# A hybrid decoder layer on eight cores: a reordered stick-breaking loop, paired row matmuls, and other queue positions and weight slots

## The diff under test

The gated scores run as pairs: for each sub-block the r = 0 and the r = 1 matmul stand next to each other, four matmuls behind each of the last four steps of key group 4 (none in group 5). `gla_outputs` runs its four full-array matmuls first, then the four 64-row ones, r = 0 and r = 1 side by side. In the loop, `values(d-2)` follows `scores(d)`, then `turned(d-1)`, then all five memory steps; one more `values` stands behind the loop. `osum1` moves from bank 2 to bank 0, behind `mixT0`. All four `gg` pieces are converted ahead of the logarithm. The high parts of `mq1` and `mv1` are all ACT's. DVE's list behind the loop gets another order, and ACT's conversions there move with it. There are 27 raw slots in place of 25; pieces `mo0` 0 to `gu3` 2 get other predecessors, the high slots keep theirs.

```diff
-EXT = [(KEYS_DONE, 6, 4), (FIRST["wo0"], 4, 2), (FIRST["mo0"], 6, 4)]
+EXT = [(KEYS_DONE, 6, 4), (FIRST["wo0"], 6, 2), (FIRST["mq0"], 2, 0), (FIRST["mo0"], 4, 4)]
...
-RAW_AT = [0 + 4 * s for s in range(9)] + [120, 124, 92, 192, 104, 108] + [68 + 4 * s for s in range(4)] + [148 + 4 * s for s in range(6)]
+RAW_AT = [0 + 4 * s for s in range(9)] + [120, 124, 92, 192, 104, 108] + [68 + 4 * s for s in range(4)] + [144, 188] + [148 + 4 * s for s in range(6)]
...
-RAW_SLOT = slots(9, [(a, r) for a, r, _ in EXT], {13: WO0, 14: WO0})
+RAW_SLOT = slots(9, [(a, r) for a, r, _ in EXT], {13: WO0, 14: WO0, 19: MO, 20: MO})
...
-            hi.append("dve" if name == "mv0" and j < 2 or name in ("vs", "mq1", "mv1") and j >= 2 else "act")
+            hi.append("dve" if name == "mv0" and j < 2 or name == "vs" and j >= 2 else "act")
...
-GROUPS += [("o0", 1), ("o1", 5), ("osum0", 2), ("osum1", 2)]
+GROUPS += [("o0", 1), ("o1", 5), ("osum0", 2)]
...
-GROUPS += [("mixT0", 0), ("wo0", 2), ("wo1", 3), ("x2T0", 0), ...
+GROUPS += [("mixT0", 0), ("osum1", 0), ("wo0", 2), ("wo1", 3), ("x2T0", 0), ...
```

PE, the gated part and the loop:

```diff
 def gla_scores(a, b):
     for n in range(a, b):
-        r, pr, sub = n // (2 * NSUB), n // NSUB % 2, n % NSUB
+        pr, sub = n // NSUB, n % NSUB
...
-        ins = pe.matmul(bank(f"ga{r}")[:, c], kx[rows, pr, sub, :], qx[rows, 0, pr, sub * SUB:(sub + 1) * SUB], ...
+        for r in range(2):
+            rows = slice(64 * r, 64 * r + 64)
+            ins = pe.matmul(bank(f"ga{r}")[:, c], kx[rows, pr, sub, :], qx[rows, 0, pr, sub * SUB:(sub + 1) * SUB], ...
 def gla_outputs():
...
-        for pr in range(2):
-            pe.matmul(dst, at_sb[:, r, pr, :], vgo[:, h * GDV:(h + 1) * GDV], ...
-            ins = pe.matmul(dst, qx[rows, 1, pr, :], state[rows, pr, :], ...
+    for pr in range(2):
+        for r in range(2):
+            pe.matmul(dst(r, pr), at_sb[:, r, pr, :], vgo[:, h * GDV:(h + 1) * GDV], ...
+    for pr in range(2):
+        for r in range(2):
+            ins = pe.matmul(dst(r, pr), qx[rows, 1, pr, :], state[rows, pr, :], ...
 for g in range(3, 8):
     for k in range(KT):
         key_group(g, [k])
-        if (g, k // 4) in ((4, 1), (5, 0)):
-            n = (g - 4) * KT + k - 4
-            gla_scores(2 * n, 2 * n + 2)
+        if g == 4 and k in (4, 5, 6, 7):
+            gla_scores(2 * (k - 4), 2 * (k - 4) + 2)
...
 for d in range(UNITS // 2):
     scores(d)
-    more_memory(3 if d else 7)
+    if d > 1:
+        values(d - 2)
     if d:
         turned(d - 1)
-        more_memory(2)
-        values(d - 1)
+    more_memory(5 if d else 7)
+values(UNITS // 2 - 2)
 output_sums(0)
```

ACT (first block) and DVE (second block):

```diff
-            high("gg", 2, 1)
+            high("gg", 2)
             st.settle()
             act.activation(gt[:], gt[:], ACT.Ln, bias=1.0).then_inc(log_ready, 1)
-            high("gg", 3)
...
-            high("mq0", 0, 1)
+            high("mq0")
...
             turned_high("x2", 0)
-            high("mq0", 1)
+            high("mq1", 0, 2)
...
             turned_high("x2", 1)
-            high("mq1", 0, 2)
+            high("mq1", 2)
             act.wait_ge(x2_ss, 1)
             inverse_root(r2, x2ln, x2s[:, 2:3], 1.0 / D, r2_ready)
-            high("mv1", 0, 2)
+            high("mv1")
```

```diff
+            low("mq0", 0, 1)
             dve.wait_ge(xres_landed, 16)
             residual("wo0", 0)
-            low("mq0", 0, 1)
+            low("mq0", 1, 2)
             turned_scaled("x2", 0)
+            low("mq0", 3)
+            residual("wo1", 1)
             turned_low("x2", 0)
-            residual("wo1", 1)
-            low("mq0", 1, 1)
             turned_scaled("x2", 1)
+            low("mq1", 0, 1)
+            turned_low("x2", 1)
             dve.wait_ge(x2_sq, 2)
             dve.tensor_tensor(x2s[:, 2:3], x2s[:, 0:1], x2s[:, 1:2], ALU.add).then_inc(x2_ss, 1)
-            turned_low("x2", 1)
-            low("mq0", 2)
-            low("mq1")
-            low("mv1", 0, 2)
+            low("mq1", 1)
             dve.wait_ge(r2_ready, 1)
             st.mark(dve.tensor_tensor(r2sq, r2, r2, ALU.mult))
-            for n in range(2):
-                wait_full(dve, f"mq{n}")
-                dve.tensor_copy(q_sb[:, n * HALF:(n + 1) * HALF], bank(f"mq{n}")).then_inc(freed(f"mq{n}"), 1)
-            low("mv1", 2, 1)
+            query_half(0)
+            low("mv1", 0, 3)
+            query_half(1)
+            low("mv1", 3)
             dve.wait_ge(q_sq, 4)
```

More of the change, by code:

```diff
@@ L100 @@
 KEYS_DONE = FIRST["ks"] + 3
-EXT = [(KEYS_DONE, 6, 4), (FIRST["wo0"], 4, 2), (FIRST["mo0"], 6, 4)]
+EXT = [(KEYS_DONE, 6, 4), (FIRST["wo0"], 6, 2), (FIRST["mq0"], 2, 0), (FIRST["mo0"], 4, 4)]
 WO0, WO = range(FIRST["wo0"], FIRST["wo0"] + 4), range(FIRST["wo0"], FIRST["wo1"] + 4)
-RAW_AT = [0 + 4 * s for s in range(9)] + [120, 124, 92, 192, 104, 108] + [68 + 4 * s for s in range(4)] + [148 + 4 * s for s in range(6)]
+MO = range(FIRST["mo0"], FIRST["mo1"] + 4)
+RAW_AT = [0 + 4 * s for s in range(9)] + [120, 124, 92, 192, 104, 108] + [68 + 4 * s for s in range(4)] + [144, 188] + [148 + 4 * s for s in range(6)]
 HI_AT = [36 + 4 * s for s in range(8)] + [128, 200.125, 96, 100] + [84, 88] + [96, 100, 132, 136]
-RAW_SLOT = slots(9, [(a, r) for a, r, _ in EXT], {13: WO0, 14: WO0})
+RAW_SLOT = slots(9, [(a, r) for a, r, _ in EXT], {13: WO0, 14: WO0, 19: MO, 20: MO})
 HI_SLOT = slots(8, [(a, h) for a, _, h in EXT], {10: WO, 11: WO})
@@ L140 @@
 GROUPS += [(f"z{u}", (2, 0)[u % 2]) for u in range(UNITS)] + [(f"aT{u}", 3 + u % 2) for u in range(UNITS)]
-GROUPS += [("o0", 1), ("o1", 5), ("osum0", 2), ("osum1", 2)]
+GROUPS += [("o0", 1), ("o1", 5), ("osum0", 2)]
 GROUPS += [(f"mem{g}", 6 + g % 2) for g in range(6)]
-GROUPS += [("mixT0", 0), ("wo0", 2), ("wo1", 3), ("x2T0", 0), ("kh0", 6), ("kh1", 7), ("kh2", 4), ("kh3", 5),
+GROUPS += [("mixT0", 0), ("osum1", 0), ("wo0", 2), ("wo1", 3), ("x2T0", 0), ("kh0", 6), ("kh1", 7), ("kh2", 4), ("kh3", 5),
            ("x2T1", 1), ("mq0", 2), ("mq1", 3), ("qT0", 6), ("mem6", 4), ("qT1", 7), ("sc0", 0), ("sc1", 1), ("mem7", 5),
@@ L679, in gla_scores @@
                 for n in range(a, b):
-                    r, pr, sub = n // (2 * NSUB), n // NSUB % 2, n % NSUB
+                    pr, sub = n // NSUB, n % NSUB
                     if n == 0:
                         pe.wait_ge(gm_ready, 1)
[L683 to L689, removed]
+                        wait_bank(pe, "ga0")
+                        wait_bank(pe, "ga1")
+                    c = slice(pr * P + sub * SUB, pr * P + (sub + 1) * SUB)
+                    for r in range(2):
+                        rows = slice(64 * r, 64 * r + 64)
+                        ins = pe.matmul(bank(f"ga{r}")[:, c], kx[rows, pr, sub, :], qx[rows, 0, pr, sub * SUB:(sub + 1) * SUB], start=True,
+                                        stop=True)
+                        if n == 2 * NSUB - 1:
+                            ins.then_inc(full(f"ga{r}"), 1)
             def gla_outputs():
@@ L695, in gla_outputs, with dst @@
                 wait_evacuated(pe, "vg")
[L696 to L699, removed]
-                    for pr in range(2):
-                        h = 2 * pr + r
[L702 to L705, removed]
+                wait_bank(pe, "go0")
+                wait_bank(pe, "go1")
+                def dst(r, pr):
+                    return bank(f"go{r}")[:, pr * GDV:(pr + 1) * GDV]
+                for pr in range(2):
+                    for r in range(2):
+                        h = 2 * pr + r
+                        pe.matmul(dst(r, pr), at_sb[:, r, pr, :], vgo[:, h * GDV:(h + 1) * GDV], start=pr == 0, stop=False, skip_group_check=True)
+                for pr in range(2):
+                    for r in range(2):
+                        rows = slice(64 * r, 64 * r + 64)
+                        ins = pe.matmul(dst(r, pr), qx[rows, 1, pr, :], state[rows, pr, :], start=False, stop=True, skip_group_check=True)
+                        if pr == 1:
+                            ins.then_inc(full(f"go{r}"), 1)
             for g in range(3, 8):
@@ L1531, in residual, with query_half @@
                 dve.tensor_tensor(xres[:, c], xres[:, c], bank(group), ALU.add).then_inc(freed(group), 1)
+            def query_half(n):
+                wait_full(dve, f"mq{n}")
+                dve.tensor_copy(q_sb[:, n * HALF:(n + 1) * HALF], bank(f"mq{n}")).then_inc(freed(f"mq{n}"), 1)
+            low("mq0", 0, 1)
             dve.wait_ge(xres_landed, 16)
             residual("wo0", 0)
-            low("mq0", 0, 1)
+            low("mq0", 1, 2)
             turned_scaled("x2", 0)
+            low("mq0", 3)
+            residual("wo1", 1)
             turned_low("x2", 0)
-            residual("wo1", 1)
-            low("mq0", 1, 1)
             turned_scaled("x2", 1)
+            low("mq1", 0, 1)
+            turned_low("x2", 1)
             dve.wait_ge(x2_sq, 2)
             dve.tensor_tensor(x2s[:, 2:3], x2s[:, 0:1], x2s[:, 1:2], ALU.add).then_inc(x2_ss, 1)
-            turned_low("x2", 1)
-            low("mq0", 2)
```

(12 more changed lines are left out.)

## The program it belongs to

```python
def stick_breaking_attention(q, k, v):      # 8 heads of 64
    ...
        z = jnp.einsum('bhqd,bhkd->bhqk', q_blk, k_blk).astype(jnp.float32) * scale
        log_beta = jax.nn.log_sigmoid(z)
        log_1m = jnp.where(strict, jax.nn.log_sigmoid(-z), 0.0)
        rev = lax.cumsum(log_1m, axis=3, reverse=True)
        A = jnp.where(strict, jnp.exp(log_beta + rev - log_1m), 0.0)
        outs.append(jnp.einsum('bhqk,bhkd->bhqd', A, v_blk))

def reference(x, mem, ...):
        h = rms_norm(x, mix_norm_w[l])
        x = x + parallel_mixer(h, ...)      # gated linear attention and stick-breaking heads, then w_out
        h = rms_norm(x, xattn_norm_w[l])
        mem_n = rms_norm(mem, mem_norm_w[l])
        x = x + memory_cross_attention(h, mem_n, ...)   # 4 heads of 256, 256 memory tokens
        h = rms_norm(x, ffn_norm_w[l])
        x = x + swiglu(h, w_gate_up[l], w_down[l])
```

## The kernel as it stood

| | us |
|---|---|
| median of 3 runs | 403.81 (403.57 to 403.85) |
| the profiled execution | 403.99 |
| its span (slowest core, first to last instruction) | 402.0 |
| PE busy | 389.8 (97%) |
| DVE busy | 270.4 (67%) |
| ACT busy | 253.6 (63%) |
| spans of the eight cores | 399.6 to 402.0 |
| share of the span in the chain that ended last | PE 80%, DMA 6%, SP's queue 5%, DVE 4%, ACT 3% |

### Its profile

One profiled execution on the slowest core, in us unless ns is written; L12 is line 12 of the kernel. 1 busy time (PEld: TensorE's weight loads), 2 busy tenths in 40 slices (PEclk: granted clock), 3 DMA queues, 4 the chain that ended last, 5 costly groups with the idle time before them and its releaser, 6 DMA issues.

```text
span 402.0 us, 5729 instructions; the slowest of 8 cores (399.6 to 402.0 us)
## 1 busy us (share of the span) xinstructions
PE 389.8 (97%) x2096; PEld 321.0 (80%) x2096; DVE 270.4 (67%) x343; ACT 253.6 (63%) x400; POOL 2.4 (1%) x15
## 2 busy tenths in 40 slices
PE   7998998999999999999999998998999999999996
PEld 7997876888999797777676776877888888888885
DVE  1666137853822554626999964599488999999874
ACT  4557696577721305026688899576586998777771
POOL 2000000000000000000000000000000000000000
PEclk9999999999999999999999999999999999999999
DMA  7996936366833050048943315999459999999961
GB/s 205 287 327 196 286 126 185 130 208 181 238 106 124 35 155 3 2 157 249 317 169 104 106 54 164 307 337 339 142 195 291 335 342 345 320 311 339 342 232 52
DMA packets 24282, 83.86 MB, mean 209 GB/s; under 512 B 2832, under 2 KB 4160, under 8 KB 24128
## 3 DMA queue, kind: packets, MB, share of 16 engines
q1 hardware_dynamic: 24256, 83.51, 64.4%
HBM read 82.97 MB, written 0.52 MB: 208 GB/s over the span
## 4 chain that ended last, share of the span: by engine, by line
PE 80%; DMA 6%; SPq 5%; DVE 4%; ACT 3%; issue 2%; DVEq 0%; ACTq 0%
PE ps_all L483 23%; PE ps_all L485 22%; PE ps_all L484 22%; DMA xn<-x_n 6%; PE ps_all L518 4%; PE ps_all L730 2%; DVE wlo L1277 2%; PE ps_all L757 2%; SPq L422 2%; SPq L426 1%; PE ps_all L686 1%; SPq L401 1%; ACT whi L926 1%; PE ps_all L859 1%; ACT xn L931 1%
## 5 line engine op out<-in xcount | busy, mean ns | idle before, releaser
L1277 DVE TENSOR_TENSOR wlo<-raw,whi 128x1024 fp32r<-128x1024 f32 x128 | 150.3, 1220 | 30.7 <-ACT whi L926 30.2
L926 ACT ACTIVATE whi<-raw 128x1024 fp32r<-128x1024 f32 x120 | 120.2, 1056 | 8.9 <-DMA raw<-weights 8.6
L483 PE MATMUL ps_all<-whi,hTb_hi 128*128 128x512 f32 x104 | 41.1, 395 | 0.7 <-ACT whi L926 0.6
L485 PE MATMUL ps_all<-wlo,hTb_hi 128*128 128x512 f32 x104 | 40.6, 390 | 0.0
L484 PE MATMUL ps_all<-whi,hTb_lo 128*128 128x512 f32 x104 | 40.6, 390 | 0.0
L483 PE MATMUL ps_all<-whi,xhi 128*128 128x512 f32 (+1 forms) x96 | 37.0, 386 | 2.4 <-DVE kgt L1294 1.3
L485 PE MATMUL ps_all<-wlo,xhi 128*128 128x512 f32 (+1 forms) x96 | 36.6, 381 | 0.0
L484 PE MATMUL ps_all<-whi,xlo 128*128 128x512 f32 (+1 forms) x96 | 36.5, 381 | 0.0
L483 PE MATMUL ps_all<-whi,mhi 128*128 128x512 f32 x64 | 27.2, 425 | 0.0
L483 PE MATMUL ps_all<-xhi,whi 128*128 128x512 f32 x64 | 26.0, 406 | 0.0
L485 PE MATMUL ps_all<-wlo,mhi 128*128 128x512 f32 x64 | 25.1, 392 | 0.0
(11 more groups left out here) (222 smaller groups left out, 754.6 us busy)
## 6 DMA issues: line engine op xcount, KB each, us to landing
raw<-weights SPq DMA_DIRECT2D x128, 512.0 KB, 12.1
xn<-x_n SPq DMA_DIRECT2D x15, 512.0 KB, 5.6
xraw<-x_t SPq DMA_DIRECT2D x7, 512.0 KB, 9.9
kgraw<-w_kg SPq DMA_DIRECT2D x8, 136.0 KB, 9.5
xn<-mem_n SPq DMA_DIRECT2D x2, 512.0 KB, 7.6
mraw<-mem_t SPq DMA_DIRECT2D x1, 1024.0 KB, 6.0
xraw<-x_t SPq DMA_DIRECT2D x2, 256.0 KB, 3.8
xres<-x_n SPq DMA_DIRECT2D x1, 512.0 KB, 4.7
```

What stands on the lines that cost most here:

```text
L483: pe.matmul(dst, s_hi, m_hi, start=first, stop=False, skip_group_check=True)
L485: return pe.matmul(dst, s_hi, m_lo, start=False, stop=last, skip_group_check=True)
L926: act.activation(w_hi_of(p)[:], raw[RAW_SLOT[p][0]][:], ACT.Identity).then_inc(hi_made["act"], 1)
L1277: dve.tensor_tensor(w_lo_of(p)[:], raw[RAW_SLOT[p][0]][:], w_hi_of(p)[:].bitcast(F32), ALU.subtract).then_inc(lo_made["dve"], 1)
```

## Timing with the edit

Run time went down by 2.2%.

The changed kernel takes 395.11 us in the median of five runs (394.24 to 395.42), the kernel before 403.81: a ratio of 0.978 with a 95% interval of 0.9768 to 0.9797. The profiled execution took 394.24 us with a span of 392.5; its counterpart of before took 403.99 with 402.0. Within each kernel the profile is one execution; after, it is the fastest of the five. The forecast was 394.6.

The account below looks back on a forecast made before the run. TensorE, busy in 97% of the span at full clock, was taken to bound the kernel. Terms -1.3 - 3.1 - 1.6 + 0.4 - 1.1 - 2.5 = -9.2 us gave 394.8 profiled, 394.6 median; range 393.2 to 397.4.

Parts of the forecast that it names:

- Gated scores: Key steps' insertions: four paired ones in place of eight single ones, 0.77 us each, -3.1 us.
- outputs: Gated outputs: grouping full-array and paired half-array matmuls takes 1.56 us in place of 3.22, -1.6 us.
- queries: Query steps behind the loop: DVE's new order and casts moved to ACT remove PE's stalls, -2.5 us.
- x2's link: Query stage: low part of x2's second half ready at 261.5, needed at 261.6; 0.2 us left for it.
- gg: Output gate: piece 3 ready before its step is due, so PE's wait goes, -1.3 us.
- osum1: Behind the loop: with osum1 in bank 0, wo0 no longer waits for ACT's reading, -1.1 us.
- The loop: Reordered periods: mask with values behind it costs 0.13 us in periods 2, 4 and 6, +0.4 us (0 to +0.6).
- pairs in series: Rival: row groups' weight loads served one at a time, gain shrinks by 1.8 + 0.4, 396.8 us; chance 0.07.
- in part: Rival: gated pairs overlap only partly, 395.7 us midway or 395.3 at 77% of two; chance 0.05.
- the stalled loop: Rival: late weights make all seven loop periods wait, 404.6 us and more; slower has 0.04, nearly all this.
- the waiting query stage: Rival: PE waits at step 4 of mq0 for low parts, 1.14 to 2.3 us, 395.7 to 396.9; chance 0.13.
- Reordering gains more: Rival: mask costs nothing between scores and values, and x2's link fits, 394.0 us; chance 0.05.

Follow-up runs that it names:

- the second job: Second run of the changed kernel with the fourth gg piece converted behind the logarithm again: that stretch +1.4 us; total time not used.
- old slots: Changed kernel with the 25 raw slots and predecessors of before: 394.8 us in the median of four, ratio 0.9771 to the kernel before.
- one insertion: Changed kernel with all 16 gated scores in one place and the loop's mask behind the values: 393.51 and 393.81 us in its two full-clock executions.
- the first four experiments: Changed kernel with, one each: scores unpaired, loop in old order, osum1 in bank 2, old DVE/ACT order behind the loop; stretches +1.76, 0.0, 1.72 us in all, +2.49.
- the unpaired scores: Changed kernel with four insertions of four gated scores, each of one row group only: scores to outputs 12.28 us, +1.76, on core 1.

## Looking back

### Why the prediction was right

The forecast was 394.8 for the profiled execution and 394.6 for the median; they came out at 394.24 and 395.11.

- **Gated scores, outputs and queries** came out as worked out: -3.05, -1.60 and -2.49 for -3.1, -1.6 and -2.5. Undone one at a time they give back 1.76 (the pairing alone, for the 1.8 of the rival in series), 1.60 and 2.49. All three were sums of distances between starts, and each had its nearest row in the same kernel. Three steps of the working were less good than their results. The 1.8 of the series was said to follow from 0.56 less 0.1 at either end; that leaves 0.36 for four passes, 0.09 each and not 0.112 (the run gives 0.88 for eight, 0.11 each). The comparison for the pairs took 3.61, the length of a row, for sixteen passes; to the next start (283.21) it is 3.26, so four passes in series would take 1.6 and not 1.8, still well above the 1.06. And the 0.2 that the queries were left for x2's link did not go there: the link held, but the sixteen steps take 11.14 and not 10.96, mostly because the first and the fifth take 0.78 and 0.77. That the -2.5 came out to 0.01 is in part luck.
- **gg** gave -1.40 for -1.3. The forecast counted only the delay of one step; the step behind the wait takes longer too, 0.78 us before (65.12 to 65.90) and 0.77 with the old order back (65.53 to 66.30 on core 0 of the second job), where the others take 0.68, and that is the rest.
- **osum1** was mis-sized: -1.48 for -1.1. The step that failed is "now it starts when the sum is issued, at 244.54 + 0.59". The 0.59 is the length of the row, and the prediction had itself said that costs are read from distances between starts. `wo0` starts 0.24 us behind the sum, so the stretch shrinks to that and not to 0.59. About 0.1 us is paid back in the steps behind.
- **The loop** was mis-sized: 0.0 for +0.4. The mask does cost what the forecast feared: moved behind the values it gives back 0.17 us in each of three periods, for the forecast's 0.13. What the forecast left at nothing is the other change in the order: odd periods, which have no mask, got 0.06 us shorter (6.60 to 6.54), even ones only 0.08 longer (6.71 to 6.79). If the 0.06 holds in all seven periods, which the even ones can't show by themselves, it is 0.4 and balances the masks. "Three again" counted the changes of shape, and took them as equal; which of them is the cheaper one was not separated. The rule of the Trainium skill (TensorEngine Tiling (Array Packing), Key Properties) that a change of tiling mode drains the array agrees with the 0.17 us of the mask. The sum without the mask's term, 394.2 (394.4 for the profiled execution), has the loop's 0.0, though by a balance and not by a mask that costs nothing.
- **The slots** were worth 0, as said, and the feed-forward part had its 81.67 us without the two slots as well, with PE almost 10 us earlier.
- **What the forecast lacked** is anything on the differences between the cores, and on the state tiles, the one stage ahead of the end that did not move whole with PE. The last of their x tiles is released to PE by a transfer, ACT's high part and DVE's low part in a row. Timeline of ACT, DVE and PE on core 6 of the changed kernel:

```profile
129.81 1.06 ACT L1027 ACTIVATE xthi<-xn 128x1024 fp32r<-128x1024 f32 x1 [7.13 <-DMA xn<-x_n]
130.90 1.23 DVE L1369 TENSOR_TENSOR xtlo<-xn,xthi 128x1024 fp32r<-128x1024 f32 x1 [6.96 <-ACT xthi L1027]
...
132.23 0.35 PE L484 MATMUL ps_all<-ktokhi,xthi 128*128 128x256 f32 x1 [1.21 <-issue]
```

PE waits 1.21 us there; the profile names no releaser, but PE starts 0.10 us behind the end of the low part. In the changed kernel three cores have such a wait (0.60, 1.09 and 1.21), before two had (0.66 and 0.21): on the mean 0.25 us a core more, which is the +0.26 of the table. The two other profiles at full clock (old slots; one insertion) agree, with stage means of 37.32 and 37.19. But cores 0 to 3 of the first four experiments, which are the changed kernel up to there and had the full clock in this stretch, took 36.84 in the mean, no more than the 36.87 of the same cores before; so it is not shown that the +0.26 belongs to the change. In the changed kernel the three that wait are the three of the longest span, so there it costs more than the mean.

PE's last start moved by 9.76 us in the mean of the cores, the profiled time by 9.75, the median by 8.70; the slowest core's span was 392.5 in the profiled run and 392.9 to 393.7 in the other four. That the first two of these are alike is chance. On core 4, the slowest in both profiles, PE's last start moved by 10.75. Of this 1.66 lies ahead of the gates, where the two kernels have the same program (50.29 us for 51.95; in the mean of the cores 50.69 for 50.80). And from PE's last start to the end of the span it took 4.89 us for 3.62, as the last transfers of the output landed later; before, such late ones stood on cores 0 and 6, where PE ended first. Issues of the output on core 4, before and after (KB each, median us to landing):

```profile
out<-xres SPq DMA_DIRECT2D x2, 128.0 KB, 1.8
...
out<-xres SPq DMA_DIRECT2D x2, 128.0 KB, 2.7
```

So the microsecond between the chain and the median lies in the differences between the cores, of which the wait at the state tiles, the output's landing and the start are three; their shares in the median were not shown. The sum's own error has the other sign: the chain gained 9.76 for the forecast's 9.2, and the differences between the cores took 1.06 of it back. That the median is only 0.5 us off is therefore in part luck. Why the last x tile comes later on some cores stays open, and so does whether the earlier `gg` has a part in it: the runs made for that had the lower clock.

Of the rivals, pairs in series and in part were excluded by the unpaired scores (1.00 us to the next step, for 0.57 in pairs), the stalled loop by the absence of a wait on `att`, the waiting query stage by PE's sixteen steps without a bracket. The estimate of 0.73 us for two tiles from the Trainium skill (TensorE: Matmul & The Clock Gate, Measured speedup vs the span model) was too high by 0.16; no run here has the four tiles that the page measured. "Reordering gains more" had the loop's 0.0, but not its reason, and its 0.2 for the link did not come.

### What to carry to other kernels

Where one engine is busy in 97% of the span, look at what its short, odd-shaped instructions cost between long ones, and at which of them can share the array: here half of the gain came from ordering 24 small matmuls. Cost such an edit from distances between starts in the same trace, at both of its ends, and never from a row's length. Group what is odd-shaped into as few places as the data allow: each place less was worth another 0.32 to 0.33 us.

### What the runs showed of the hardware

- Two row groups overlap wholly even at 32 columns. Four float32 matmuls of 64 rows and 32 columns take 0.44 us in pairs and 0.88 in series (insertions of 1.46 and 1.90 us less 0.685 for the step and 0.33 for the entry and exit).
- Entry and exit of such an insertion between 128x512 steps cost 0.33 us (1.00 us for three fewer; 1.29 for four fewer, unpaired), more than the 0.2 that the forecast had taken from single rows.
- What a change of shape costs depends on its neighbours: a mask of 128 rows costs 0.17 us more between scores and values than between values and transposes (even periods of 6.79 and 6.63 us). A period without a mask takes 6.54 us with scores, values and transposes in a row and 6.60 with memory steps between them.
- The two output transfers of 128 KB landed 1.8 to 1.9 us after their issue (median of the two) on six cores of each kernel, and 2.7 to 3.3 on the other two: cores 0 and 6 before, 0 and 4 after. Why was not tried.
- In the job of the one insertion, one pair of cores had a granted clock of 0.925 to 0.946 in five of that kernel's seven executions, and in none of the eleven of the kernel before and the four with the old slots. Whether the kernel has a part in that was not tested.
- In the unpaired run the granted clock of three of cores 0 to 3 fell in the very stretch of the gated scores, and rose again behind it. Windows of PE on core 0 of that run (stretch, length, busy, clock, DMA share, GB/s):

```profile
152.00:157.00 5.00, 5.00 (x27) 0.84 0.00 0
157.00:162.00 5.00, 5.00 (x18) 0.50 0.00 0
162.00:167.00 5.00, 5.00 (x15) 0.63 0.01 3
167.00:172.00 5.00, 5.00 (x31) 1.00 0.00 0
```

The level of 0.50 is 1.2 of 2.4 GHz. On core 1, and on the same four cores with the scores in pairs (three kernels of the same job, 10.52 us each), the clock stayed full there. What decides between the cores was not tried.
